# A new row order in the projection, the mixer's first loads issued among the last weight loads, and new places in the mixer's written order

**Trace summary.** How to read it: one execution, slowest core, us unless ns; L and a number is a source line. 1 busy time by engine, 2 the same in 40 slices (tenths; PEclk the granted TensorE clock), 3 DMA queues, 4 the chain that set the end, 5 groups by cost and what they waited for, 6 DMA issues and landing times. The chain is left out here.

```text
span 1009.6 us, 16600 instructions; the slowest of 8 cores (994.9 to 1009.6 us)
## 1 busy us (share of the span) xinstructions
PE 869.4 (86%) x6762; PEld 728.3 (72%) x6762; DVE 526.4 (52%) x1084; ACT 390.8 (39%) x611; POOL 251.5 (25%) x161
## 2 busy tenths in 40 slices
PE   2799999999999943777979979899996589999996
PEld 2577878787888943664658756677875489999995
DVE  3654229231766602679646759868224483334432
ACT  5565343434334510242423433435341453333332
POOL 4313220111214401130100122110063142444431
PEclk9999999999999985898776888999897789999998
DMA  7422222121323395673462572330650495455511
GB/s 210 146 84 71 84 62 83 46 84 61 105 89 115 102 212 159 182 113 63 93 103 65 102 119 56 86 58 21 169 163 9 132 285 195 186 184 187 194 58 42
DMA packets 88491, 115.58 MB, mean 114 GB/s; under 512 B 44128, under 2 KB 70112, under 8 KB 84704
## 3 DMA queue, kind: packets, MB, share of 16 engines
q1 hardware_dynamic: 73872, 102.07, 37.5%
q10 hardware_dynamic: 14544, 12.45, 3.9%
HBM read 94.35 MB, written 20.15 MB: 113 GB/s over the span
## 5 line engine op out<-in xcount | busy, mean ns | idle before, releaser
L325 POOL TENSOR_TENSOR proj_w_lo<-proj_w_raw,proj_w_hi 128x1024 fp32r<-128x1024 f32 x25 | 69.5, 2783 | 222.2 <-ACT proj_w_hi L343 222.2
L72 PE MATMUL proj_acc<-layer_h_new,proj_w_hi 128*128 128x512 f32 (+2 forms) x296 | 107.7, 364 | 2.5 <-ACT proj_row L365 2.5
L74 PE MATMUL proj_acc<-layer_h_new,proj_w_lo 128*128 128x512 f32 (+2 forms) x296 | 103.9, 351 | 0.0
L73 PE MATMUL proj_acc<-layer_h_new,proj_w_hi 128*128 128x512 f32 (+2 forms) x296 | 103.8, 351 | 0.0
L2314 POOL TENSOR_TENSOR out_w_lo<-out_w_raw,out_w_hi 128x1024 fp32r<-128x1024 f32 x22 | 73.3, 3334 | 114.1 <-ACT out_w_hi L2375 114.1
L72 PE MATMUL out_bank<-out_h_hi,out_gu_hi 128*128 128x256 f32 x352 | 100.3, 285 | 1.4 <-DVE out_h_lo L2450 1.4
L73 PE MATMUL out_bank<-out_h_lo,out_gu_hi 128*128 128x256 f32 x352 | 100.2, 285 | 0.0
L74 PE MATMUL out_bank<-out_h_hi,out_gu_lo 128*128 128x256 f32 x352 | 100.1, 284 | 0.0
L72 PEld LDWEIGHTS out_bank<-out_h_hi,out_gu_hi 128*128 128x128 f32 x352 | 68.1, 194 | 2.5 <-DVE out_h_lo L2450 1.8
L73 PEld LDWEIGHTS out_bank<-out_h_lo,out_gu_hi 128*128 128x128 f32 x352 | 68.2, 194 | 0.7
L74 PEld LDWEIGHTS out_bank<-out_h_hi,out_gu_lo 128*128 128x128 f32 x352 | 68.1, 193 | 0.0
(11 more groups left out here) (360 smaller groups left out, 1953.2 us busy)
## 6 DMA issues: line engine op xcount, KB each, us to landing
out_gu_raw<-in_w_gate_up SPq DMA_DIRECT2D x22, 1024.0 KB, 6.9
proj_w_raw<-in_w_in SPq DMA_DIRECT2D x26, 512.0 KB, 4.0
out_w_raw<-in_w_down SPq DMA_DIRECT2D x22, 512.0 KB, 4.4
turn_xt<-in_x SPq DMA_DIRECT2D x16, 512.0 KB, 5.9
dkv<-proj_work ACTq DMA_DIRECT2D x6, 1024.0 KB, 5.3
layer_late<-rows SPq DMA_DIRECT2D x32, 192.0 KB, 7.0
layer_late<-dkv SPq DMA_DIRECT2D x16, 384.0 KB, 5.0
proj<-proj_row ACTq DMA_DIRECT2D x4, 1024.0 KB, 3.9
```

Of the source, the lines that this page charges most:

```text
L72: pe.matmul(out, w_hi, a_hi, start=start, stop=False)
L73: pe.matmul(out, w_hi, a_lo, start=False, stop=False)
L74: return pe.matmul(out, w_lo, a_hi, start=False, stop=stop)
L325: pool.tensor_tensor(w_lo[:, r % SPLIT, :], w_raw[:, r % RAW, :], w_hi[:, r % SPLIT, :].bitcast(F32), ALU.subtract).then_inc(lo_done, 1)
```

**Starting point.**

- three runs: 1010.45, 1012.93, 1013.7 us
- the profiled execution: 1011.35 us, span 1009.6 us on core 4, the slowest
- spans of the cores: 994.9 to 1009.6 us
- projection, until the next block's first instruction: 389.1 us
- mixer: 389.1 to 794.5 us
- PE, DVE, ACT, POOL busy: 86%, 52%, 39%, 25% of the span
- moved by transfers: 115.58 MB, 114 GB/s mean

**Task.**

```python
h = rms_norm(x, norm_w[0]);  proj = h @ w_in          # 1024 -> 26 tiles of 128 columns
o_dn  = gated_deltanet(...)     # 4-tap convolution + silu of q, k, v; q and k normalised by head;
                                # then a chunked triangular solve and a scan over 32 chunks of 64 tokens
o_cf  = conformer_conv(...)     # value * sigmoid(gate), 31-tap convolution, layer norm, silu
o_nsa = nsa_mixer(...)          # attention: compressed keys, 8 selected blocks, a window of 512
x = x + rms_norm(concat(o_dn, o_cf, o_nsa) @ w_out, norm_w[1])
h = rms_norm(x, norm_w[2])
x = x + rms_norm((silu(h @ w_gate) * (h @ w_up)) @ w_down, norm_w[3])
```

**Patch.**

1. `ROWS`: `T_DV + 1` moves from row 15 to 13, `T_DV + 2` from 18 to 15, `T_VC` from 13 to 18. `silu_row` becomes rows 13, 15 and 18. The sizes of the rows at each number stay as they were.
2. SP's program: the store of the decay rows moves to the load of row 12; decays, constants, `compress` for keys and `values` follow the raw weights of row 22, once the second piece of `T_VC` (row 18) is summed; `keys_values` follows the raw weights of row 23. `compress` for values and `window` stay behind the last raw weights.
3. The places of nearly all streams of the mixer are new numbers, and with them the written order on each engine.

```diff
-    T_SM, T_DK, T_CF, T_KS, T_DK + 1, T_CF + 1, T_VS, T_DK + 2, T_CF + 2, T_KC, T_DV, T_CF + 3, T_DQ, T_VC, T_DQ + 1, T_DV + 1,
-    T_DZ, T_DQ + 2, T_DV + 2, T_DZ + 1, T_DZ + 2, T_KW, T_NQ, T_VW, T_NQ + 1, T_NQ + 2)]
+    T_SM, T_DK, T_CF, T_KS, T_DK + 1, T_CF + 1, T_VS, T_DK + 2, T_CF + 2, T_KC, T_DV, T_CF + 3, T_DQ, T_DV + 1, T_DQ + 1, T_DV + 2,
+    T_DZ, T_DQ + 2, T_VC, T_DZ + 1, T_DZ + 2, T_KW, T_NQ, T_VW, T_NQ + 1, T_NQ + 2)]
-        silu_row = {13: T_DV, 18: T_DV + 1, 23: T_DV + 2}
+        silu_row = {13: T_DV, 15: T_DV + 1, 18: T_DV + 2}
...
+                if r == 12:
+                    sp.wait_ge(rows_copy, 2)
+                    for c, own_rows in enumerate(CHUNKS):
+                        sp.dma_start(rows[c].rearrange("r (n i) -> n r i", i=CHUNK), row_sb[:, :, own_rows]).then_inc(rows_sent, 16)
+                if r == 22:
+                    sp.wait_ge(summed, nth(row_of[T_VC], 1) + 1)
+                    sp.wait_ge(rows_sent, 32)
+                    first.decays(sp)
+                    first.constants(sp)
+                    stored(T_KC)
+                    first.compress(sp, "k")
+                    stored(T_VS)
+                    first.values(sp)
+                if r == 23:
+                    sp.wait_ge(conv_sent, 16 * len(conv_long))
+                    first.keys_values(sp)
             for c in range(2):
                 sp.wait_ge(cf_done, c + 1)
                 sp.dma_start(mixed[:, c, :], cf_sq[:, c, :]).then_inc(cf_sent, 16)
-            sp.wait_ge(summed, pieces_to[row_of[T_DV + 2]])
-            first.constants(sp)
-            stored(T_KC)
-            first.compress(sp, "k")
-            stored(T_VS)
-            first.values(sp)
-            sp.wait_ge(rows_sent, 32)
-            first.decays(sp)
             stored(T_VC)
             first.compress(sp, "v")
-            sp.wait_ge(conv_sent, 16 * len(conv_long))
-            first.keys_values(sp)
             stored(T_VW)
             first.window(sp)
...
-        FORM_AT = [4.375, 15.6, 38.6, 51.43, 67.6, 78.06, 89.4, 104.9, 132.9, 145.9, 163.9, 174, 193.9, 209, 218.9, 234.2]
-        SOLVE_AT = [66.7, 129.5, 188.4, 249.6]
-        APPLY_AT = [122, 137, 147, 161.4, 183.9, 196.9, 207.9, 221.8, 241.9, 257, 266.8, 281, 302.8, 315.8, 330.5, 352]
-        CARRY_AT = [138, 152.3, 169, 180.9, 199.4, 210.8, 235, 247, 258, 274.5, 292, 303.4, 321.1, 335.9, 351, 386.6]
+        FORM_AT = [2.06, 19.2, 33.9, 51.6, 68.4, 78.91, 103, 109, 132, 140, 160.8, 174.3, 194.4, 205.1, 222.1, 237]
+        SOLVE_AT = [66.8, 128.6, 188.4, 249.5]
+        APPLY_AT = [120, 131.3, 149, 159.7, 182.1, 197, 206.2, 216, 243, 255, 266.5, 276.8, 301.1, 315.4, 329.4, 347]
+        CARRY_AT = [142, 155.6, 171.2, 183, 201, 214.9, 233, 243, 264.5, 279, 291, 303, 321.2, 337, 350.3, 377.4]
```

More of the change, by code:

```diff
@@ L260, in load_x, with stored @@
                 sp.dma_start(xt[:, t % XT, :], x[t * P:(t + 1) * P, :]).then_inc(x_in[t % XT], 16)
+            def stored(tile):
+                f = longs.index(tile)
+                sp.wait_ge(row_sent[f % 2], 16 * len([t for t in longs[f % 2:f + 1:2] if t in KEYS_VALUES]))
             load_x(0)
@@ L878, in sync @@
     def sync(self, sp):
-        yield -21.1
+        yield -11.1
         sp.dma_start(self.kw[:, :], self.proj[T_KW][:, WIN_AT:]).then_inc(self.k_in, 16)
         for n in range(2, NT // 2):
-            yield 0.365 + 0.106 * n
+            yield 0.352 + 0.0956 * n
             if n == 2:
@@ L894, in tensor @@
         for n, (name, (x, first, tiles)) in enumerate(self.TURNS.items()):
-            yield 0.249 + 0.133 * (n - 2.14) if n >= 2 else -8.09
+            yield 0.258 + 0.135 * (n - 2.14) if n >= 2 else -2
             if x == "vw":
@@ L908, in vector @@
         for n, (name, (x, first, tiles)) in enumerate(self.TURNS.items()):
-            yield 0.388 + 0.11 * (n - 2.07) if n >= 2 else -2.96
+            yield 0.415 + 0.111 * (n - 2.07) if n >= 2 else -28.6
             dve.wait_ge(self.pe.sem, self.pe.after(name, 0))
@@ L940, in gpsimd @@
     def gpsimd(self, pool):
-        yield -3.69
+        yield -11.4
         pool.memset(self.kc[:, :], 0.0).then_inc(self.zeroed, 1)
@@ L1132, in sync @@
         tok = slice(t * P, (t + 1) * P)
-        yield -16.3
+        yield -18.7
         if t >= self.KV_SLOTS:
@@ L1142, in sync @@
             sh.first.decay_rows(sp, t)
-        yield 12.8
+        yield 12.2
         sp.wait_ge(self.v.sem, self.v.after("atB", t))
@@ L1177, in scalar @@
         me, v, b = self.a, self.v, t % 2
-        yield 1.04
+        yield 0.398
         act.wait_ge(v.sem, v.after("diff", t))
@@ L1196, in vector @@
         full = sh.full[t]
-        yield 0.111
+        yield -0.137
         dve.wait_ge(self.bc_in[b], t // 2 * 32 + 32)
@@ L1223, in vector @@
                 return
-            yield 1.44 + 1.86 * n
+            yield 1.92 + 1.95 * n
             if n == 0:
@@ L1257, in sync @@
         group = slice(g * DN_GROUP, (g + 1) * DN_GROUP)
-        yield 8.52
+        yield 3.42
         for t in tiles[-2:]:
@@ L1285, in gpsimd @@
         me, n = self.p, DN_BLOCK
-        yield -16.3
+        yield -9.31
         if g:
@@ L1294, in vector @@
         me, n = self.v, DN_BLOCK
-        yield 0.0923
+        yield -0.129
         dve.wait_ge(self.d_in, (g + 1) * self.BLOCKS * 16)
@@ L1312, in scalar @@
         me, n = self.a, DN_BLOCK
-        yield 36.7
+        yield 35
         act.wait_ge(self.v.sem, self.v.after(f"s{n - 2}", g))
@@ L1340, in sync @@
     def sync(self, sp, t):
-        yield -5.45
+        yield -4.29
         if t >= 2:
@@ L1362, in tensor @@
         last.then_inc(me.step("y"), 1)
-        yield 3.65
+        yield 4.18
         pe.wait_ge(a.sem, a.after("y", t))
@@ L1370, in tensor @@
         last.then_inc(me.step("x"), 1)
-        yield 5.63
+        yield 6.1
         pe.wait_ge(v.sem, v.after("xt", t))
@@ L1381, in tensor @@
             last.then_inc(me.step("u" + G), 1)
-        yield 7.93
+        yield 8.24
         pe.wait_ge(a.sem, a.after("uB", t))
@@ L1391, in scalar @@
         me, pe, sh = self.a, self.pe, self.sh
-        yield 1.89
+        yield 2.35
         wait(act, pe.sem, pe.before("x", t))
@@ L1414, in vector @@
         g, i, n = t // DN_GROUP, t % DN_GROUP, DN_BLOCK
-        yield 4.57
+        yield 4.39
         dve.wait_ge(pe.sem, pe.after("x", t))
@@ L1472, in sync @@
         sh, n = self.sh, t - NT + OWN_TILES
-        yield -1.23
+        yield -0.814
         if sh.full[t]:
@@ L1481, in tensor @@
         for c, own in enumerate(CHUNKS):
-            yield 5.88 * c
+            yield 4.82 * c
             if c == 0:
@@ L1495, in tensor @@
                             last.then_inc(me.step(f"{name}{c}{G}"), 1)
-                yield -0.935 * c + -1.96
-            yield 7.96 * c + 2.24
+                yield -0.639 * c + -15.5
+            yield 5.72 * c + 2.66
             pe.wait_ge(v.sem, v.after(f"vn{c}B", t))
@@ L1512, in tensor @@
             return
-        yield 3.52
+        yield 10.1
         pe.wait_ge(self.ends_p.sem, self.ends_p.after("on", t))
@@ L1521, in scalar @@
         me, v, sh = self.a, self.ends_v, self.sh
-        yield 8.71
+        yield 23.1
         if sh.full[t]:
@@ L1534, in gpsimd @@
         for c in range(2):
-            yield 1.4 * c - -1.84
+            yield -28.8 * c - -1.73
             self.state_in(pool, c, t)
@@ L1540, in gpsimd @@
             return
-        yield -2.31
+        yield 8.38
         pool.wait_ge(v.sem, v.after("o21", t))
@@ L1565, in vector @@
             if full:
-                yield 17.8 * c + -53.4
+                yield 20 * c + -78
                 if c == 0:
@@ L1584, in vector @@
             return
-        yield -2.61
+        yield -22.3
         ends = self.ends_v
@@ L1610 @@
     LAG = 2
-    EXP, TAKE, MASK = 0.647, 1.77, 0.803
+    EXP, TAKE, MASK = 1.45, -0.0718, 0.649
     S_RING = AHEAD + 1
@@ L1739, in sync @@
     def sync(self, sp, t):
-        yield -0.0651
+        yield -0.556
         wait(sp, self.p.sem, self.p.before("qz", t))
@@ L1744, in sync @@
         if t == 0:
-            yield -0.00869
+            yield -0.0204
             self.compress.products_done(sp)
@@ L1897, in gpsimd @@
         places = self.places(t)
-        yield -0.0941
+        yield -0.249
         if t == 0:
@@ L1915, in gpsimd @@
         if t == 0:
-            yield 0.00242
+            yield 0.0444
             self.compress.products_done(pool)
@@ L1922, in gpsimd @@
         at, cost = places["q", 1, 1]
-        yield at + 1.93 * cost
+        yield at + -1.02 * cost
         pool.wait_ge(v.sem, v.after("cr", t))
@@ L1939, in gpsimd @@
         at, cost = places["q", 3, 1]
-        yield at + 28.1 * cost
+        yield at + 20.7 * cost
         pool.wait_ge(v.sem, v.after("selb", t))
@@ L2106, in sync @@
     def sync(self, sp, x):
-        yield 2.62
+        yield 10
         for t in (NT - 2, NT - 1):
@@ L2128, in scalar @@
     def scalar(self, act):
```

(4 more changed lines are left out.)

74 lines of the change are left out of this document (34 added, 40 removed).

**Forecast.** Bounds: PE in the projection, transfers from 365.5 to 395.5 us, written order and latencies in the mixer. 1011.35 - 9.5 (earlier mixer start) + 0 (new places) = 1001.9 us, as a median 1003; range 991 to 1017.

**Effect.** The edit saved 0.55% of the run time.

Over 19 runs of each kernel on the same chip, the changed kernel takes 1005.36 us (median) against 1010.71 us before: 0.9945 of the time, with a 95% interval from 0.9925 to 0.9966. That is 5.4 us gained where 9.5 were forecast. Some executions take longer, with the cores of one die at a lower granted clock; the ratios leave them out, and of the profiles shown only that of both_decays is from one (die medians 983.8 and 994.3 us). The profiled execution took 1008.84 us, its span is 1007.1 us, and its slowest core is core 2 (980.3 to 1007.1 us over the cores).

The account below looks back on a forecast made before the run.

Parts of the forecast that it names:

- two marks of failure: Forecast counted as wrong if row 15's gap is under 8 us or the mixer's own 399 us change by over 5.
- The row 15 gap: Projection, row 15: PE idles 13.1 us before its sum of squares, behind DVE's 12.5 us long convolution and ACT's work.
- Half the clock behind the gap: Projection, after row 15's gap: PE runs at half clock for some 4 us, losing about 2 us.
- Raw weights cost nothing: Projection, rows 23 to 25: early loads don't delay raw weights; cost nothing, cover some 15 us.
- The other danger: ACT's store of `T_VC` held in the burst makes row 21's weights 4 us late; taken as 0 of [0, 4].
- From PE's end to the mixer: Mixer start: last query copy, issue, landing and block change take about 5 us after PE's end, first matmul 0.5 later.
- New places at nothing: Mixer: the new places only reorder; taken as 0 us of [-9.2, +13.6].
- Rival 3: Last value tile's store takes 31.8 us, SP stands before `keys_values`, row 24's weights late; price 6 us, 1008; chance 0.13.
- Rival 4: Mixer's second solve: form 7's matrices come over 9.5 us later, gain gone; 1017 at the full 13.6; chance 0.19.
- Rival 2: Row 15: no wait, DVE does the long convolution before the conformer; 24 us gained, 988; chance 0.05.
- Rival 5: Conv store lands no earlier, so transfers aren't brought forward in effect; mixer starts at 389, 1012; chance 0.04.
- rival 1: Mixer: the new places give what the last carry's place says, 9.2 us more, 994; chance 0.17.

Follow-up runs that it names:

- both_decays: Kernel before with early loads, new places and old row order, plus the decay loads moved behind the last raw weights: 0.9877 of the kernel before.
- dve_order: Changed kernel with half of the conformer's second tile moved behind row 15's convolution work on DVE, its mean at row 18: 0.9881 of the kernel before.
- weights_first: Changed kernel with `compress` for keys (2.1 MB) moved behind the last raw weights: 0.9913 of the kernel before.
- decays_late: Changed kernel with only the decay loads (0.8 MB) moved behind the last raw weights: 0.9920 of the kernel before.
- loads_only: Kernel before with early loads alone, old row order and old places, `keys_values` behind `compress` for values: 0.9870 of the kernel before.
- the first two runs: Kernel before with only the new places, 0.9970; changed kernel with the old places, 0.9968; both against the kernel before.
- places_only: Kernel before with all new places, without the row order or the early loads: 0.9970 of the kernel before.

**Why the prediction was right or wrong.**

Right in direction, too large in size: of 9.5 us of earlier start the median core has 4.3, the two slowest cores 2.7. Its two marks of failure were not reached, the first narrowly: a row 15 gap under 8 us (8.46), and a mixer changed by more than 5 us (3.3 on the slowest core). That the total came as near as it did is partly luck, for errors of opposite sign stand in it. In PE's end, the gap of row 15 is 4.6 us less than in the sum and the clock behind it 0.6 more, while row 23 brings 8.1 + 2.4 us that weren't there: 6.5 in all, and PE ends 6.05 us later than forecast. The new places then gave back 2 to 3 us that weren't counted either. Point by point:

- **The row 15 gap: right place and cause, wrong size.** 8.46 us behind ACT's square, where 13.1 stood in the sum. The term that failed is the long convolution, taken at 12.5 us from the earlier trace rows; here it is 292.32 to 300.76, 8.4 us. DVE's timeline of the changed kernel shows it, with a later one of the same kind:

```profile
292.32 1.28 DVE L559 TENSOR_SCALAR proj_work<-proj_row,proj_taps_dn 128x2048 f32<-128x2048 f32 x1
293.64 7.12 DVE L562 SCALAR_TENSOR_TENSOR proj_work<-proj_row,proj_taps_dn,proj_work 128x2048 f32<-128x2048 f32 x3
...
314.88 11.16 DVE L562 SCALAR_TENSOR_TENSOR proj_work<-proj_row,proj_taps_dn,proj_work 128x2048 f32<-128x2048 f32 x3
```

POOL's timeline of the kernel before, beneath the convolution of the earlier trace rows, with [idle before <- what ended it], shows why:

```profile
303.82 2.53 POOL L325 TENSOR_TENSOR proj_w_lo<-proj_w_raw,proj_w_hi 128x1024 fp32r<-128x1024 f32 x1 [20.08 <-ACT proj_w_hi L343]
309.61 7.96 POOL L325 TENSOR_TENSOR proj_w_lo<-proj_w_raw,proj_w_hi 128x1024 fp32r<-128x1024 f32 x2 [3.26 <-ACT proj_w_hi L343]
```

The three passes take 7.12 us when POOL makes no low part beneath them, 9.15 with one such subtract, 11.16 with two or three, in every one of these triples that I read in the two traces, but for one subtract: there POOL was the one held (4.25 us for its subtract, not 2.40). The row that I priced by had POOL working beneath it. In row 13 of the changed kernel it doesn't, for ACT stands waiting for this very convolution and makes no high parts, so POOL has nothing to subtract. dve_order turns it round: there the same convolution of `T_DV + 1` has two subtracts beneath it and takes 11.17 us. The Trainium skill, "SBUF — State Buffer", section "Who interferes with whom", says that a DVE instruction with two inputs in SBUF contends with a GpSimd instruction that reads SBUF, and that the one which comes first holds the other off; the traces agree, in both directions.

- **Half the clock behind the gap: right.** 2.6 us at 0.50, where 2 stood in the sum.
- **"Raw weights cost nothing": wrong, and the step that mattered most.** The raw weights of row 23 could be asked for once row 21's low part was done, at 344.88 + 2.38 = 347.26. SP, still at its early issues, asked at 351.31; they landed 14.7 us later (median of the kernel 3.8), and ACT had idled 12.48 us for them:

```profile
344.88 2.38 POOL L328 TENSOR_TENSOR proj_w_lo<-proj_w_raw,proj_w_hi 128x1024 fp32r<-128x1024 f32 x1 [16.58 <-ACT proj_w_hi L346]
...
366.01 1.06 ACT L346 ACTIVATE proj_w_hi<-proj_w_raw 128x1024 fp32r<-128x1024 f32 x1 [12.48 <-DMA proj_w_raw<-in_w_in]
```

  The cover was put at 15 us; it was 6.9. That is an estimate from these rows: asked for at 347.26, landed in 3.8 us and split and used 3.5 us later, as here (366.01 to 369.55), row 23 would have been ready at 354.6, and PE came to it at 361.5 (not at 365, since row 15 had cost it less). SP's early issues, 20 us (331.33 to 351.3) where 13 stood, took 4.0 us of the cover, the slower landing 10.9: 14.9 - 6.9 = 8.0, and PE waited 8.1. Price: 8.1 us of gap and 2.4 of clock on the slowest core, 3.5 to 8.1 us of gap over the cores. weights_first and decays_late showed the cause. The other danger, a held issue of the store of `T_VC`, was rightly taken at nothing: at 343.32 ACT issued it in 0.33 us.
- **From PE's end to the mixer: 5.4 us forecast, 6.1 found.** On six of the eight cores the change of the block ends PE's wait, as forecast; on cores 2 and 3 it is the window load, which SP issues at 387.83 after 12.4 us of waiting for the store of `T_VW`. But PE ends at 386.65, not 380.6, for a reason that the sum didn't have.
- **Row order and early loads taken as one bargain.** The prediction counted the gap of row 15 as the price of the early loads. loads_only showed that it was no price: they can have the old row order, and are then worth 13 us.
- **New places at nothing: too cautious by 2 to 3 us,** by the first two runs.
- **Rivals.** Rival 3 had the price nearly right (6 us; 8.1 found) and the place and cause wrong: keys and values were issued at 351.82, straight behind the raw weights, so SP didn't stand for their store. That store went out ahead of the burst and took 8.9 us. Its premise holds only where loads are issued behind the store: 24.1 us in both_decays and 31.8 before, but 10.6 in loads_only, where the store went out at 363.12, behind the last of `compress` for values. Rival 4 is out: DVE's wait at the second solve is 9.5 us, 10.04 before, and starts no later from the mixer's first matmul. Rival 2 is out, as DVE kept the written order. Rival 5 is out: the store, issued at 328.99, had landed long before `keys_values` went out at 351.82. Something like rival 1's 9.2 us appears on a mean core of places_only (395.5 to 385.6 us in the mixer) but not on the slowest.

**What to carry to other kernels.**

Price an edit against the wait that it is paid from, and then take that wait away in thought: the same row order cost 0.24% while a 30 us wait followed its 8.5 us gap, and 0.8% more beside the edits that take that wait away. Before a bundle of edits is accepted, time it without each of its parts: here the part that was to prepare the gain was the one that consumed it. And when a duration is read from a row to price the operation elsewhere, look at what the neighbouring engine did beneath that row.

**What the runs showed of the hardware.**

- The same three fp32 passes of 128 x 2048 on DVE take 7.12, 9.15 or 11.16 us, in steps of 2.0 us, by how many subtracts POOL does beneath them; in one case POOL was held instead, 4.25 us for 2.40.
- Loads that repeat a value for 64 partitions hold the transfer engines at 0.84 and more of their time with 32 to 58 GB/s for 8 us; without them the same stretch has 135 to 324.
- The same 1 MB store took 29.7 to 32.7 us (before) and 20.9 to 24.1 (both_decays) where it was issued with `compress` for values still going out, and 8.9 to 13.7 on all 24 cores where it was issued behind the last of these loads.
- The eight cores, with the same program, took from 376.9 to 402.3 us for the mixer in one execution, at mean granted clocks of 0.82 to 0.90 of 2.4 GHz; why the spread is wider with the new places isn't shown.
